# A tile's long and short matmuls in another order

## What was changed

`turned_tile` issues the same eight matmuls on the same operands into the same bank, in the order long, short, short, long, long, short, short, long. The matmul that closes a tile's sum (`stop`) and signals that a block is used is now a long one.

```diff
                 c = slice(P * j, P * j + P)
                 for k in range(GK):
-                    mm(ps[:, bank], w_hi[:, s % HI, k, c], T[:, GK * kg + k], start=kg == 0 and k == 0, stop=False)
-                for k in range(GK):
-                    ins = mm(ps[:, bank, 0:SEQ], w_lo[:, s % LO, k, c], T[:, GK * kg + k, 0:SEQ], start=False,
-                             stop=kg == KG - 1 and k == GK - 1)
+                    t = GK * kg + k
+                    first, last = kg == 0 and k == 0, kg == KG - 1 and k == GK - 1
+                    if k % 2 == 0:
+                        mm(ps[:, bank], w_hi[:, s % HI, k, c], T[:, t], start=first, stop=False)
+                    ins = mm(ps[:, bank, 0:SEQ], w_lo[:, s % LO, k, c], T[:, t, 0:SEQ], start=False, stop=False)
+                    if k % 2 == 1:
+                        ins = mm(ps[:, bank], w_hi[:, s % HI, k, c], T[:, t], start=False, stop=last)
                 return ins
```

## What the kernel has to compute

```python
def conv_glu_ffn(x, w_in, conv_w, conv_b, w_out):
    S = x.shape[1]
    h = x @ w_in                       # (256 x 2048) @ (2048 x 11264)
    hp = jnp.pad(h, ((0, 0), (CONV_WIDTH - 1, 0), (0, 0)))
    hc = conv_b + hp[:, 0:S] * conv_w[0]
    ...
    return (jax.nn.gelu(gate, approximate=False) * val) @ w_out
```

```python
    h = x @ w_in                       # retention_pool_mixer: (256 x 2048) @ (2048 x 5120)
    h = x @ w_qkv + b_qkv              # swa_sink_attention:   (256 x 2048) @ (2048 x 2560)
```

## Where the time went without the edit

| what | value |
| --- | --- |
| median time | 2160.08 us |
| the profiled execution: its time, its span | 2159.09 us, 2157.3 us |
| TensorE busy with matmuls | 2090.5 us (97%), 10996 matmuls |
| VectorE, ScalarE busy | 68%, 42% |
| share of lines 1107 and 1109 in the chain that ended last | 34% and 17% |
| mean granted clock of TensorE | 0.986 |
| DMA | 390.39 MB, 53.9% of 16 engines' span |

### Profiler output for the unedited kernel

One profiled execution on the slowest core, in us unless ns is written; L12 is line 12 of the kernel. 1 busy time (PEld: TensorE's weight loads), 2 busy tenths in 40 slices (PEclk: granted clock), 3 DMA queues, 4 the chain that ended last, 5 costly groups with the idle time before them and its releaser, 6 DMA issues.

```text
span 2157.3 us, 27677 instructions
## 1 busy us (share of the span) xinstructions
PE 2090.5 (97%) x10996; PEld 1786.5 (83%) x10996; DVE 1458.6 (68%) x1564; ACT 902.2 (42%) x852; POOL 90.5 (4%) x29
## 2 busy tenths in 40 slices
PE   8999998999999999999998999889999999999996
PEld 7888887788888888888877888778888888888885
DVE  5434455977766677666768666587776767767677
ACT  4433434344444344434444554443443444344342
POOL 0000000300000000000003001030000000000001
PEclk9999999999999999999999999999999999999998
DMA  8654374555555555555544335446555555555551
GB/s 305 220 189 162 107 264 137 188 203 194 177 193 188 195 183 193 181 193 190 176 147 167 127 117 176 156 156 228 181 194 193 178 194 191 178 195 194 192 179 59
DMA packets 194077, 390.39 MB, mean 181 GB/s; under 512 B 6409, under 2 KB 8803, under 8 KB 192995
## 3 DMA queue, kind: packets, MB, share of 16 engines
q1 hardware_dynamic: 193731, 389.31, 53.9%
q10 hardware_dynamic: 288, 0.26, 0.0%
HBM read 387.18 MB, written 2.10 MB: 180 GB/s over the span
## 4 chain that ended last, share of the span: by engine, by line
PE 94%; DVE 4%; ACT 1%; issue 0%; DMA 0%; DVEq 0%; ACTq 0%
PE ps L1107 34%; PE ps L1109 17%; PE ps L1120 12%; PE ps L1122 12%; PE ps L1121 12%; PE ps L1099 2%; PE ps L1100 1%; DVE w_lo L698 1%; DVE T L758 1%; PE ps L1132 1%; PE ps L1386 1%; PE ps L1369 0%; PE ps L1251 0%; DVE xres L798 0%; ACT w_hi L455 0%
## 5 line engine op out<-in xcount | busy, mean ns | idle before, releaser
L698 DVE TENSOR_TENSOR w_lo<-raw,w_hi 128x2048 fp32r<-128x2048 f32 x355 | 839.1, 2366 | 449.9 <-PE ps L1109 339.7
L455 ACT ACTIVATE w_hi<-raw 128x2048 fp32r<-128x2048 f32 x355 | 680.1, 1918 | 1033.5 <-PE ps L1109 602.1
L1107 PE MATMUL ps<-T,w_hi 128*128 128x512 f32 x3136 | 860.1, 396 | 10.9 <-DVE w_lo L698 10.9
L1107 PEld LDWEIGHTS ps<-T,w_hi 128*128 128x128 f32 x3136 | 539.2, 190 | 88.7 <-issue 15.3
L1109 PEld LDWEIGHTS ps<-T,w_lo 128*128 128x128 f32 x3136 | 482.5, 189 | 67.0
L1109 PE MATMUL ps<-T,w_lo 128*128 128x256 f32 x3136 | 499.9, 281 | 0.0
L1120 PE MATMUL ps<-w_hi,gT 128*128 128x512 f32 x672 | 261.6, 389 | 1.1 <-DVE gT L919 1.1
L1122 PE MATMUL ps<-w_hi,gT 128*128 128x512 f32 x672 | 261.8, 390 | 0.0
L1121 PE MATMUL ps<-w_lo,gT 128*128 128x512 f32 x672 | 261.8, 390 | 0.0
L1120 PE MATMUL ps<-w_hi,T 128*128 128x512 f32 (+1 forms) x512 | 199.0, 389 | 0.7 <-DVE T L712 0.7
L1122 PE MATMUL ps<-w_hi,T 128*128 128x512 f32 (+1 forms) x512 | 197.0, 385 | 0.0
(11 more groups left out here) (130 smaller groups left out, 1042.0 us busy)
## 6 DMA issues: line engine op xcount, KB each, us to landing
raw<-ffn_w_in SPq DMA_DIRECT2D x176, 1024.0 KB, 5.0
raw<-ffn_w_out SPq DMA_DIRECT2D x88, 1024.0 KB, 5.0
raw<-even_w_in SPq DMA_DIRECT2D x39, 1024.0 KB, 5.1
raw<-attn_w_qkv SPq DMA_DIRECT2D x20, 1024.0 KB, 5.3
raw<-even_w_out SPq DMA_DIRECT2D x16, 1024.0 KB, 5.1
raw<-attn_w_out SPq DMA_DIRECT2D x16, 1024.0 KB, 5.1
arena<-ln_gain SPq DMA_DIRECT2D x4, 1024.0 KB, 7.1
arena<-ln_bias SPq DMA_DIRECT2D x4, 1024.0 KB, 9.1
```

The lines of the kernel that those rows point to most:

```text
L455: nc.scalar.activation(w_hi[:, s % HI], raw[:, s % RAW], ACT.Copy).then_inc(hi_ready, 1)
L698: vec.tensor_tensor(w_lo[:, s % LO], raw[:, s % RAW], w_hi[:, s % HI].bitcast(F32), ALU.subtract).then_inc(lo_ready, 1)
L1107: mm(ps[:, bank], w_hi[:, s % HI, k, c], T[:, GK * kg + k], start=kg == 0 and k == 0, stop=False)
```

## Forecast, written ahead of the run

The prediction took back-to-back TensorE matmuls as the bound: 784 turned tiles at 1.40 us, some 1100 us, half of the span. With each matmul's price unchanged, it expected 2161 us, range 2152 to 2170.

## Timing with the edit

The edit hardly moved the run time (-0.4%).

The changed kernel takes 2149.83 us (median of 7 runs, 2149.44 to 2153.11), the kernel before 2159.79 us beside it. The ratio is 0.996, with a 95% interval from 0.9949 to 0.9972: by the medians 10 us faster, by the interval 6 to 11 us, small but clear of the noise. The profiled executions have spans of 2157.3 and 2147.8 us.

A forecast was written before the change was run, and what follows sets the result against it.

The forecast's parts named there:

- TensorE alone sets the pace there: Turned tiles: 3136 long and 3136 short matmuls run back to back, the long ones waiting only 10.9 us in all.
- the earlier first use of the low weights adds no wait: Turned tiles: both halves of the weights are there before the tile begins, so using the low half earlier adds no wait.
- A long one costs 0.23 to 0.24 and a short one 0.12, whatever stands before it: Fixed matmul prices, read from the first chunks, where both widths alternate one by one; claimed to hold in any order.
- a tile stays at 1.40 us: Turned tiles: if each matmul keeps its price, tile time stays at 1.40 us and the kernel's time doesn't change.
- the use of the alternating stretches as a bound: Strongest way to slower: four alternating pairs take 1.42 us against 1.40 in long runs; slower by over 0.2% had chance 0.28.
- a price of 0.02 us for six changes of width: Turned tiles: two more width changes per tile would then cost about 6 ns, 5 us over 784 tiles, ending at 2165 us.
- There is no sign of short ones being held up by their neighbours: Turned tiles: claimed that the rows show no delay of short matmuls which the new order could relieve.
- The rival to the faster side: Short matmuls beside long ones regain 5 to 10 ns of weight waiting: 2150 to 2155 us; faster by over 0.2%: 0.20.

## Afterwards

### Why the prediction was wrong

The forecast was 2161 us, within 2152 to 2170, and the kernel took 2149.8.

The main cause of the 10 us: in the turned tiles (four long matmuls of 512 columns with weights from `w_hi` and four short ones of 256 with weights from `w_lo`) TensorE went from one matmul to the next almost without a wait, and there a short one held it for 118.5 ns on average where four stood in a row, and for 115.2 ns where two did, while a long one only went from 232.1 to 233.1 ns. A tile went from 1402.5 to 1393.3 ns, and there are 784 of them, which is 7.2 us. The other 2 to 3 us are of the size by which runs of one kernel differ. That the order in pairs does it is shown by runs that had pairs without another trait of the change each: with the short matmuls on other rows, so that no neighbours stream the same moving tile, 2151.1 us; with each tile ending short as before, 2151.7 us; with all weights from one buffer (the product with their low part left out), 2151.8 us. The kernels with four in a row, the one before among them, stayed at 2158.8 to 2159.9 us, also where the tile ended long.

Point by point:

- That TensorE alone sets the pace there was right: its idle time ahead of the turned tiles' matmuls was 10.9 us before and 10.8 us after, ahead of 784 tiles.
- That the earlier first use of the low weights adds no wait was right, by the same number.
- The step that failed: "A long one costs 0.23 to 0.24 and a short one 0.12, whatever stands before it", and from it that a tile stays at 1.40 us. The runs showed instead that the price depends on the order: 3.3 ns less for each short one in pairs, 1.0 ns more for each long one, 9.2 ns less for a tile. The fixed price was read from a stretch in which the two widths alternate, in lengths rounded to 0.01 us. Eight roundings of up to 5 ns can hide 40 ns a tile. The starts of tiles many apart give the price to about a nanosecond (twelve tiles in 16.84 us before, nine in 12.54 us after), and those of before were there to be read; but for the new order only a run could give them.
- The second flaw was the use of the alternating stretches as a bound. Four in a row were read as 1.40 us a tile and alternation as 1.42, so pairs were taken to lie between them, at a price of 0.02 us for six changes of width. By that price alternation in every turned tile would have cost 16 us; it did make the kernel slower, but by 4.5 us, 2164.2 us. And pairs, with four changes of width a tile, cost 1393 ns, less than four in a row with two. Nor has alternation one price: in the trace of the kernel before, twelve alternating pairs take 4.24 us in one block and 4.16 us in the next, 1413 or 1387 ns for a tile's worth. The cost isn't a price per change of width.
- "There is no sign of short ones being held up by their neighbours" was an absence at the resolution of the rows. The short ones were in fact 3.3 ns dearer before than in pairs. The rival to the faster side put 2150 to 2155 us on such a relief, and the time came out at 2149.8, just beyond its edge. Its sum was loose: two more short ones of a tile stand beside a long one, and at 5 to 10 ns each that is 8 to 16 us, not 5 to 10. That the short ones waited for their weights, its reason, is not shown by any run.

What is left open is why the order matters. At half of full speed (granted clock 0.50) it doesn't. The chain of waits of the changed kernel from 387 to 395 us, with a long matmul, two short ones, a long one, and then the first of these a tile on:

```profile
390.35 0.43 PE ps L1110
390.78 0.43 PE ps L1111 x2
391.21 0.43 PE ps L1113
...
392.91 0.43 PE ps L1110
```

A tile takes 2.56 us there, a long matmul 427 ns and a short one 213 ns. These are the times of 512 and 256 columns at 1.2 GHz, and the kernel before has the same distances at this clock in runs of four; in the kernel that alternates a tile takes 2560 ns at this clock as well. At 2.4 GHz the columns alone would be 213 and 107 ns, and what is added depends on the order: four long and four short ones together need about 122 ns more than their 1280 ns of columns before and 113 ns in pairs; alternating it is 133 ns in most tiles and 107 in some. So the gain comes out of an overhead that shows only at the faster clock. The Trainium skill, in "TensorE: Matmul & The Clock Gate", section "Back-to-back issue gap", gives the gap of an isolated matmul of N columns as N / 1.2 ns at the slow clock and N / 2.4 + 2.5 ns at the fast one, and about 131 ns for a 512-column matmul in a sustained stream of weight loads and matmuls. The trace agrees with the first at the slow clock. At the fast one, with a weight load for every matmul, it has 227 ns for the 512-column matmuls of `plain_tile`, and in the turned tiles, on average over each kernel, 232 to 236 ns for the long ones and 115 to 119 ns for the short ones; an estimate by the page's rule for an isolated one would be 216 and 109 ns, and 131 ns for 512 columns is nowhere. The measurement decides. Whether the extra comes from the weight loads that run beside the matmuls, from the reading of the moving data, or from the sequencer wasn't tried apart.

### What to carry to other kernels

Where TensorE runs without a pause, the order of wide and narrow matmuls is worth an experiment even though the work stays the same: here pairs saved 0.7% of a tile against runs of four and 1.1% against the average of alternation. A cost as small as that has to be read from starts that are many tiles apart, not from single rows, and in more than one stretch, because one order can have two prices; and two tried orders don't bound a third. Where a change moves several traits at once, kernels that keep the gain while giving up one trait each find the cause quickly.

### What the runs showed of the hardware

- The cost of an order isn't a price per change of width: per tile of four 512-column and four 256-column matmuls it is 1393 ns in pairs and 1402 to 1403 ns in runs of four.
- Alternation has two levels, about 1387 ns a tile (105 of 764 undisturbed tiles) and 1409 to 1421 ns (nearly all others), in the same kernel, at the same granted clock and with the same instructions. In all 18 stretches that follow blocks of `plain_tile` it is the dearer one from the second tile on. What picks the level, and whether alternation can be held at the cheaper one, which would be below pairs, no run shows.
- Where the runs are cut into tiles and banks, and which operands the matmuls read, changed the price of runs of four and of pairs by no more than 1 ns a tile.
- The distances between starts repeat to the nanosecond or nearly, in cycles that need not be those of the tile. In the alternating kernel, around 1000 us, they go 241, 120, 235, 114, 232, 118 ns and then over again: six matmuls, where a tile has eight. Something beside the tile's own pattern has a beat there; what it is, no run shows.
- The same 512 columns cost 227 ns each where all matmuls of a stretch are that wide (`plain_tile`) and 232 to 236 ns on average where narrow ones are mixed in, though there activations and weights have also changed places, so the two aren't told apart.
